# Mirrored cores: one direction of the chunk state left out for four of nine token tiles

## The diff under test

Cores 4 to 7 get the token sequence, the context, the convolution taps, the spatial weights and the directions' parameters mirrored by the host, which mirrors their output back. On every core the first four tiles then lie on the later side, so they count for direction 1 alone. The scan takes 256 columns for tiles 4 to 8 and 128 columns for tiles 0 to 3; VectorE's multiply for direction 0 leaves out the first bank (tiles 0 to 2). The sizes of all inputs stay.

```diff
+ONE_WAY, TWO_WAY = 4, 3
...
-                for c in range(NT):
-                    ins = pe.matmul(PS[:, 6, 0:2 * P].rearrange("p (d e) -> p d e", d=2), btok[:, c, g * P:(g + 1) * P], xw[:, :, c * P:(c + 1) * P],
-                                    start=c == 0, stop=c == NT - 1)
+                for c in range(ONE_WAY, NT):
+                    pe.matmul(PS[:, 6, 0:2 * P].rearrange("p (d e) -> p d e", d=2), btok[:, c, g * P:(g + 1) * P], xw[:, :, c * P:(c + 1) * P],
+                              start=c == ONE_WAY, stop=False)
+                for c in range(ONE_WAY):
+                    ins = pe.matmul(PS[:, 6, P:2 * P], btok[:, c, g * P:(g + 1) * P], xw[:, 1, c * P:(c + 1) * P], start=False, stop=c == ONE_WAY - 1)
...
-                for d in range(2):
-                    dve.tensor_tensor(xw[:, d, :].rearrange("p (b q e) -> p b q e", b=3, e=HD),
-                                      PS[:, 3:6, 0:3 * P].rearrange("p b (q e) -> p b q e", e=HD),
-                                      wt[:, d, m].rearrange("p c l -> p (c l)").rearrange("p (b q) -> p b q", b=3).unsqueeze(3).to_broadcast([P, 3, 6, HD]),
+                for d, b0 in ((0, TWO_WAY // 3), (1, 0)):
+                    n = 3 - b0
+                    dve.tensor_tensor(xw[:, d, b0 * 3 * P:].rearrange("p (b q e) -> p b q e", b=n, e=HD),
+                                      PS[:, 3 + b0:6, 0:3 * P].rearrange("p b (q e) -> p b q e", e=HD),
+                                      wt[:, d, m].rearrange("p c l -> p (c l)").rearrange("p (b q) -> p b q", b=3)[:, b0:, :].unsqueeze(3).to_broadcast([P, n, 6, HD]),
                                       ALU.mult).then_inc(S["xw_ready"], 1)
...
+        back = int(core >= CORES // 2)
+        xl, xc = A(x)[0][flips[back]], A(ctx)[0][flips[back]]
+        place = CORES - 1 - core if back else core
+        t0 = place * P
...
-            t = (core + 1 + s) % CORES * P
+            t = (place + 1 + s) % CORES * P
```

More of the change, by code:

```diff
@@ L1772 @@
     cols = lambda a: A(a).reshape(-1, P).T
-    par = np.concatenate([cols(ada_b), cols(norm_mix_g), cols(norm_mlp_g), cols(ssd_norm_g), cols(cf_ln_g), cols(cf_ln_b), cols(cf_b_dw),
-                          cols(cf_b_pw1), cols(cf_b_pw2), cols(ssd_conv_b), cols(ssd_conv_w), cols(cf_w_dw),
-                          cols(np.repeat(A(ssd_d)[0], HD)), cols(final_norm_g)], axis=1)
+    flips = (slice(None), slice(None, None, -1))
+    par = [np.concatenate([cols(ada_b), cols(norm_mix_g), cols(norm_mlp_g), cols(ssd_norm_g), cols(cf_ln_g), cols(cf_ln_b), cols(cf_b_dw),
+                           cols(cf_b_pw1), cols(cf_b_pw2), cols(ssd_conv_b), cols(A(ssd_conv_w)[0][f]), cols(A(cf_w_dw)[0][f]),
+                           cols(np.repeat(A(ssd_d)[0], HD)), cols(final_norm_g)], axis=1) for f in flips]
     r = np.arange(P)
@@ L1784 @@
         "sgln": np.concatenate([A(sg_ln_g)[0], A(sg_ln_b)[0]]),
-        "sgb": np.ascontiguousarray(A(sg_b)[0][:, (np.arange(WIN) + P - HC) % P]).reshape(-1),
-        "sgw": np.ascontiguousarray(A(sg_w)[0].transpose(2, 0, 1)).reshape(P, -1),
-    }
-    wdt = w_dt.reshape(KT, P, 2 * HEADS).transpose(1, 0, 2).reshape(P, -1)
-    rec = np.concatenate([A(ssd_dt_bias).reshape(-1), A(ssd_a_log).reshape(-1)])
+    }
+    sgb = [np.ascontiguousarray(A(sg_b)[0][:, f][:, (np.arange(WIN) + P - HC) % P]).reshape(-1) for f in flips]
+    sgw = [np.ascontiguousarray(A(sg_w)[0][:, f, f].transpose(2, 0, 1)).reshape(P, -1) for f in flips]
+    wdt = [w_dt.reshape(KT, P, 2, HEADS)[:, :, f].transpose(1, 0, 2, 3).reshape(P, -1) for f in flips]
+    rec = [np.concatenate([A(ssd_dt_bias)[0][f].reshape(-1), A(ssd_a_log)[0][f].reshape(-1)]) for f in flips]
     every = lambda row: np.broadcast_to(row, (P, len(row)))
-    xl, xc = A(x)[0], A(ctx)[0]
     in_maps = []
     for core in range(CORES):
-        t0 = core * P
+        back = int(core >= CORES // 2)
+        xl, xc = A(x)[0][flips[back]], A(ctx)[0][flips[back]]
+        place = CORES - 1 - core if back else core
+        t0 = place * P
         parts, halos = [], []
@@ L1820 @@
         halo = np.concatenate([np.concatenate(halos), win_ok]).astype(np.float32)
-        few = np.concatenate([par, wdt, every(rec), every(halo), tokm.reshape(P, -1), tri[:, 2 * P:]], axis=1)
-        in_maps.append({**shared, "xT": xT, "few": np.ascontiguousarray(few)})
+        few = np.concatenate([par[back], wdt[back], every(rec[back]), every(halo), tokm.reshape(P, -1), tri[:, 2 * P:]], axis=1)
+        in_maps.append({**shared, "xT": xT, "few": np.ascontiguousarray(few), "sgb": sgb[back], "sgw": sgw[back]})
     if "nc" not in _CACHE:
@@ L1826 @@
     res = run_bass_kernel_spmd(_CACHE["nc"], in_maps, core_ids=list(range(CORES)))
-    y = np.concatenate([res.results[core]["out"].transpose(2, 1, 0).reshape(P, D) for core in range(CORES)])
+    y = np.concatenate([res.results[core]["out"].transpose(2, 1, 0).reshape(P, D)[flips[core >= CORES // 2]] for core in range(CORES)])
     return y.reshape(1, TOK, D)
```

## The program it belongs to

```python
def ssd_bidirectional(xs, dt_f, dt_b, a_f, a_b, bm, cm, h0_f, h0_b):
    flip = lambda t: jnp.flip(t, axis=1)
    y_f, h_f = ssd_chunked(xs, dt_f, a_f, bm, cm, h0_f)
    y_b, h_b = ssd_chunked(flip(xs), flip(dt_b), a_b, flip(bm), flip(cm), h0_b)
    return y_f + flip(y_b), h_f, h_b
...
    # ssd_chunked, per chunk of 128 tokens:
    states = jnp.einsum('bcjgn,bcjgrp->bcgrpn', bc, xc * to_end[..., None])
...
for i in range(2):      # layer 0: hybrid mixer (SSD + spatial gating), layer 1: Conformer
    h = h + g1 * mixer_i(modulate(h, ...))
    h = h + g2 * sq_relu_mlp(modulate(h, ...), mlp_w1[i], mlp_w2[i])
return rmsnorm(h, final_norm_g)
```

## Where the time went without the edit

| | us |
|---|---|
| median of 3 runs (lowest, highest) | 759.7 (758.73, 760.18) |
| profiled execution, span of its slowest core | 755.3 |
| spans of the eight cores | 741.3 to 755.3 |
| TensorE busy | 691.1 (92%) |
| VectorE busy | 470.5 (62%) |
| ScalarE busy | 342.2 (45%) |
| state products, line 643, TensorE busy | 34.2 (144 instructions) |
| modulation products on `adar`, line 1276, VectorE busy, and idle before them | 75.5, 38.8 |

### One profiled run, no edit

How to read it: one execution, slowest core, us unless ns; L and a number is a source line. 1 busy time by engine, 2 the same in 40 slices (tenths; PEclk the granted TensorE clock), 3 DMA queues, 4 the chain that set the end, 5 groups by cost and what they waited for, 6 DMA issues and landing times.

```text
span 755.3 us, 12441 instructions; the slowest of 8 cores (741.3 to 755.3 us)
## 1 busy us (share of the span) xinstructions
PE 691.1 (92%) x4371; PEld 617.6 (82%) x4371; DVE 470.5 (62%) x843; ACT 342.2 (45%) x591; POOL 56.2 (7%) x92
## 2 busy tenths in 40 slices
PE   0599999889999979999998999899989978899996
PEld 0255579778899869999998999899989977788885
DVE  2543999787898787436433543331246984588885
ACT  4545566555566468224202111293020015578772
POOL 0000000111110100010010111110000000022000
PEclk9999999989999989999999999999999997999999
DMA  8993010656645654299999999999967601899981
GB/s 256 330 312 123 29 37 29 184 163 161 158 131 156 185 196 164 73 297 344 328 321 351 314 337 348 336 326 346 338 251 237 210 1 58 296 330 342 348 297 29
DMA packets 34796, 171.28 MB, mean 227 GB/s; under 512 B 3728, under 2 KB 7984, under 8 KB 21168
## 3 DMA queue, kind: packets, MB, share of 16 engines
q1 hardware_dynamic: 21696, 125.66, 50.7%
q0 software_dynamic: 11520, 41.95, 16.9%
q10 hardware_dynamic: 1520, 2.89, 1.5%
HBM read 169.93 MB, written 0.54 MB: 226 GB/s over the span
## 4 chain that ended last, share of the span: by engine, by line
PE 69%; DMA 13%; DVE 8%; issue 7%; ACT 2%; SPq 1%; DVEq 0%; ACTq 0%; POOLq 0%
PE PS L804 9%; DMA ring<-units 7%; PE PS L823 6%; PE PS L836 6%; DMA prod<-ada 5%; PE PS L698 5%; PE PS L767 5%; PE PS L643 4%; PE PS L583 3%; PE PS L584 3%; PE PS L585 3%; PE PS L569 3%; PE PS L715 3%; PE PS L791 3%; DVE wtt L1665 3%
## 5 line engine op out<-in xcount | busy, mean ns | idle before, releaser
L1276 DVE SCALAR_TENSOR_TENSOR adar<-adar,csil 128x1024 f32<-128x1024 f32 x62 | 75.5, 1221 | 38.8 <-DMA adar<-ada 38.4
L584 PE MATMUL PS<-u_low,ring_parts 128*128 128x450 f32 x192 | 70.3, 366 | 0.0
L1430 DVE SCALAR_TENSOR_TENSOR arena<-arena,few_s 128x1152 f32<-128x1152 f32 (+1 forms) x88 | 69.3, 850 | 0.6
L1603 DVE SCALAR_TENSOR_TENSOR sm<-PS,mod,sm 128x158 f32<-128x158 f32 (+1 forms) x32 | 11.2, 364 | 85.6 <-PE PS L804 48.3
L487 POOL DMA_DIRECT2D adar<-ada x62 | 32.9, 531 | 411.3 <-DVE adar L1276 313.6
L804 PE MATMUL PS<-big,ring 128*128 128x158 f32 x384 | 54.1, 303 | 3.5 <-ACT zt L1217 3.5
L804 PEld LDWEIGHTS PS<-big,ring 128*128 128x128 f32 x384 | 53.6, 194 | 3.8 <-issue 3.8
L1697 DVE TENSOR_TENSOR w_lo<-ring,w_hi 128x2048 fp32r<-128x2048 f32 x20 | 45.8, 2292 | 11.7 <-ACT w_hi L1200 11.7
L1185 ACT ACTIVATE wd<-sm 128x158 f32<-128x158 f32 (+1 forms) x32 | 9.3, 319 | 82.3 <-DVE sm L1603 82.2
L1200 ACT ACTIVATE w_hi<-ring 128x2048 fp32r<-128x2048 f32 x20 | 38.4, 1921 | 17.4 <-PE PS L823 6.6
L791 PE MATMUL PS<-xsw,ring 128*128 128x158 f32 x288 | 39.3, 297 | 0.0
(11 more groups left out here) (304 smaller groups left out, 1560.7 us busy)
## 6 DMA issues: line engine op xcount, KB each, us to landing
ring<-units SPq DMA_DIRECT2D x77, 1024.0 KB, 10.1
adar<-ada POOLq DMA_DIRECT2D x62, 512.0 KB, 6.2
big<-units SPq DMA_DIRECT2D x28, 1024.0 KB, 9.7
prod<-ada POOLq DMA_DIRECT2D x18, 512.0 KB, 15.3
big<-xT SPq DMA_DIRECT2D x8, 675.0 KB, 11.9
ring<-units SPq DMA_DIRECT2D x8, 512.0 KB, 5.1
abc<-acsD SPq DMA_DIRECT2D x8, 316.0 KB, 5.3
prod<-wb SPq DMA_DIRECT2D x2, 512.0 KB, 26.0
```

What stands on the lines that cost most here:

```text
L584: pe.matmul(PS[:, b, 0:SEG], w_high[:, k, :], low, start=False, stop=False)
L1276: dve.scalar_tensor_tensor(out=w, in0=w, scalar=1.0, in1=csil[:, :], op0=ALU.mult, op1=ALU.mult, accum_out=mod[:, t:t + 1]).then_inc(S["ad ...
L1430: ins = dve.scalar_tensor_tensor(out=dst, in0=src, scalar=w, in1=dst, op0=ALU.mult, op1=ALU.add)
```

## On the chip

The kernel now needs 1.1% less time.

| | before | after |
|---|---|---|
| median, us (lowest, highest) | 760.2 (758.7, 763.7), 5 runs | 752.1 (751.7, 755.1), 5 runs |
| ratio, 95% interval | | 0.989 (0.986 to 0.993): 8.2 us less, between 5.5 and 10.9 |
| profiled execution: time; span of its slowest core | span 755.3 | 752.1; 750.3 |
| spans of the eight cores in it | 741.3 to 755.3, mean 748.7 | 736.9 to 750.3, mean 745.0 |
| TensorE, VectorE, ScalarE busy | 691.1, 470.5, 342.2 | 684.5, 466.9, 342.2 |

The account below looks back on a forecast made before the run. TensorE was taken to set the pace from 156 to 266 us, with a DMA-bound stage behind. Gains of 4.25 + 0.85 + 0.45 = 5.55 us gave a forecast of 754.2 us, between 751.5 and 757.3 us.

Parts of the forecast that it names:

- A scan 0.85 us shorter, priced by the turnings: TensorE's state products: 10 wide and 8 narrow instructions, 2.16 + 0.88 = 3.04 us against 3.89 us, 0.85 us less.
- Scans 0 to 4 count, 4.25 us: State sums ahead of the end of the last X projection: all five savings count, 5 x 0.85 = 4.25 us.
- Scan 5 is hidden behind the load of the second gating weights: State sum for pair 5: it runs in the shadow of an 8.39 us load, so its saving is lost.
- Scan 6 counts, 0.85 us: State sum for pair 6: its saving counts in full, 0.85 us.
- Scan 7 counts nothing: State sum for pair 7: ahead of loads filling the DMA engines, chain over a load at 332.15 us; given nothing.
- VectorE's multiply, 0.45 us at turning 1: VectorE's multiply: one of two instructions loses a third, 0.45 us, on the chain once, at 152.77 us.
- The rival, VectorE as the pace of the X stage and no gain: X stage: VectorE, held by modulation loads, sets the pace; time stays about 759.3 us; chance of within 0.2% is 0.08.
- The gain lasts to the end: Stage behind, taken as DMA-bound with the same bytes: it begins earlier by what TensorE gained, so the gain lasts.

## Review

### Why the prediction was right in the main, and which steps missed

Here a scan is the state sum for one pair of heads, scan 0 to scan 7 in order, and turning n the transposes for pair n. A stretch is the time between the starts of two groups of TensorE's instructions, as the mean over the eight cores of one profiled execution. The change was timed twice: 8.2 us less in the first comparison, and 6.6 us less in the second, against 16 runs of the kernel before.

**Main cause.** The time fell because TensorE's sum of chunk states takes 3.05 us for a pair of heads instead of 3.89 us: eight of 18 instructions have 128 columns in place of 256, 0.111 us in place of 0.216 us each. TensorE set the pace from 156 us until the first gate projection, but for the load of the second gating weights and a few short waits. With TensorE's half of the change alone the kernel took 756.9 us against 762.0 us, and the mean over the cores of the spans fell by 6.0 us, where the whole change gave 6.3 us; with VectorE's half alone it took 761.1 us, a ratio of 0.999 (0.997 to 1.002).

**A scan 0.85 us shorter, priced by the turnings, which are 128 columns wide.** Right: 0.84 us. The Trainium skill, "TensorE: Matmul & The Clock Gate", section "Wait — 56ns, not 53.3ns?", has back-to-back matmuls at the full clock spaced by their columns divided by the clock, plus about 2.5 ns. The trace agrees with the proportion, half the columns for 0.111 against 0.216 us. That page of the Trainium skill opens with bf16 matmuls; each float32 instruction here takes about twice what its rule gives for the columns (0.056 and 0.109 us, an estimate from that page of the Trainium skill).

**Scans 0 to 4 count, 4.25 us.** Right: their stretches are 4.28 us shorter in the first trace of the change and 4.04 us in the second. They do not share it evenly. Scan 0's stretch lost 1.27 us, not 0.85, and spread from 20.9 to 23.7 us over the cores, by how much of it ran at the lower clock. The other four lost 3.0 us of the 3.4 us possible; on three of eight cores TensorE waited for VectorE's multiply at turning 6 as well as at turning 1, where on one core it did before.

**Scan 5 is hidden behind the load of the second gating weights.** Right. The load starts when the last X projection lets its buffer go, and the scan stands behind that. ScalarE turns the landed weights into parts before it copies the states, so TensorE stands idle ahead of the entry products behind the scan (line 655). In the kernel before it did so on all eight cores, for 0.9 to 3.6 us, behind scans of full length, so a shorter scan can only lengthen the wait: after the change it is 1.8 to 5.7 us. This is the slowest core of the kernel before (timeline, start us, us; idle time in brackets):

```profile
268.56 4.05 PE L643 MATMUL PS<-xw,btok 128*128 128x256 f32 x18
272.55 1.30 PE L651 MATMUL PS<-wtt,xwin 79*64 79x158 f32 x16
277.16 1.39 PE L655 MATMUL PS<-bcw,st 128*128 128x158 f32 x4 [3.32 <-ACT st L1016]
```

The stretch stayed at 9.5 to 9.6 us. With scan 5 alone put back to its old length it was 10.34 us, against 10.30 us with scan 7 put back instead, both at a lower clock; it varies more than that from one profile to the next.

**Scan 6 counts, 0.85 us.** It gave 0.58 us, on all cores. ScalarE's copy of the states came late for the shorter scan: on the slowest core the scan ends at 295.2 us, ScalarE is at other work until 296.1 us, and the copy starts at 296.14 us, the entry products behind it at 296.67 us. This wait is new, 0.2 us and once on each core. With the narrow products left out altogether the stretch got no shorter, and the wait grew to 1.1 us.

**Scan 7 counts nothing, as it stands ahead of loads that fill the DMA engines.** This is the step that failed. The stretch of scan 7 gave the full 0.84 us. With scan 7 alone put back that stretch was 0.71 us longer than with scan 5 alone put back. The prediction took a long load in the chain of waits, begun at 332.15 us, for a wall that an earlier TensorE only runs into sooner. But the chain of the kernel before reads differently when its neighbours are taken with it (320 to 350 us):

```profile
327.77 4.32 PE PS L715 x32
332.09 0.02 issue
332.11 0.02 SPq L443
332.12 0.03 issue
332.15 14.02 DMA ring<-units
346.17 0.25 issue
346.42 3.60 PE PS L715 x25
```

The load began when TensorE was done with a buffer at 332.09 us, 15 us behind the end of scan 7. It is released by TensorE and so moves with it. The loads that fill the DMA engines do so too. In the kernel before the engines had next to nothing to move up to 312 us, one load began at 313.43 us, and they were full behind the end of scan 7 at 317.24 us (windows; the last three numbers are the granted clock, the DMA share and GB/s):

```profile
308.00:312.00 4.00, 4.00 (x36) 4.00 (x35) 2.85 (x3) 1.82 (x3) 0.00 (x0) 1.00 0.02 4
320.00:324.00 4.00, 4.00 (x36) 4.00 (x35) 2.59 (x6) 0.39 (x1) 0.00 (x0) 1.00 0.93 236
```

ScalarE issues the first of four loads 0.23 us behind the end of scan 7, on all eight cores before and after. On the slowest core before, then on the slowest after, where scan 7 ends at 309.03 us:

```profile
317.47 0.65 ACTq L1146 DMA_DIRECT2D sm<-xT  x1
```

```profile
309.25 0.65 ACTq L1151 DMA_DIRECT2D sm<-xT  x1
```

The wall moves with the scan. Nor was the stretch behind it bound by DMA, as the prediction had it: TensorE worked on while the loads flew, and from the first gate projection to the spatial gating it was idle for gate weights 0.54 us on the mean of the cores before (1.2 us on the slowest) and 0.56 us after. That stretch took 37.7 us before and 37.8 us after; in other profiles with the same code there it took from 37.5 to 38.9 us, so its length alone could not have told. The same reading was right for scan 5, where the load begins ahead of the scan, and wrong here, where it begins behind it.

**VectorE's multiply, 0.45 us at turning 1.** Not seen. The multiply's two instructions did get shorter, from 2.61 to 2.20 us, but turning 1 starts at 153.8 us before and 153.9 us after on the mean of the cores. One core's start differs from another's by 5 us, by the loads of modulation weights ahead of it. With VectorE's half alone the kernel was 0.5 us faster, between 2.3 us faster and 1.1 us slower.

**The rival, VectorE as the pace of the X stage and no gain.** It didn't come, but was near. The prediction had VectorE's lead of 2.2 us shrink to just above zero, and so it did: at turning 6 VectorE's multiply ended 2.5 us ahead of TensorE's arrival before, on the mean of the cores, and 0.5 us after (1.0 us in the second trace of the change). At turnings 2 to 5 it had 3.4 to 3.6 us before and keeps 1.4 to 2.6 us. When each scan lost its four narrow products too, 0.88 us more, turning 1 to turning 6 gained 2.6 of 4.4 us, and waits for VectorE, of 0.2 to 0.9 us each, appeared at the projections of all cores. The Trainium skill's "Perfetto Trace Analysis", section "Optimization Strategies", advises to work on whatever TensorE waits for. These new waits name VectorE as that.

**The gain lasts to the end.** In the main yes, 6.3 to 6.6 us at the end in the second comparison. In the first pair of traces 1.4 us of the 5.2 us were gone behind the first gate projection. Traces with the same code there spread as much: from the first gate projection to the end took 426.5 us before, 427.9 us after, and 428.7 us with only VectorE's half, where nothing was gained ahead. So a give-back of 1 us can't be told from chance.

The forecast of 754.2 us was 5.5 us of gain; 8.2 us (5.5 to 10.9) and 6.6 us (4.3 to 8.9) were measured. The steps as measured come to 4.28 + 0.58 + 0.84 = 5.7 us. That the forecast sum is so near is in part luck: 0.45 us for the multiply and 0.27 us of scan 6 were counted that did not come, and the 0.84 us of scan 7 was left out. The rest, 0.9 us of the second figure and 2.5 us of the first, is not explained by a stretch of the trace; the intervals leave room for chance.

### What to carry to other kernels

Price a shorter instruction by one of the same width elsewhere in the trace, then count only the places ahead of the release that the chain of waits goes through. A load in the chain is a wall only if it was issued ahead of the place that gets shorter; look for what stands right before the load, and if that is the same engine, further on, then the load moves along. Before taking a second slice off the same engine look at the lead of the one that feeds it, which here fell from 2.5 to 0.5 us at its tightest place.

### What the runs showed of the hardware

Within the stretches above, the lower clock appears behind the wait at turning 1. On the slowest core of the kernel before TensorE was idle from 149 to 154 us and was granted 0.58 of 2.4 GHz from 153 to 156 us and 0.50 (1.2 GHz) from 156 to 159 us; on core 0 after the change, idle for 3.5 us, it was granted 1.00 throughout, and on core 7, idle for 3.3 us, 0.57 from 152 to 155 us:

```profile
150.00:153.00 3.00, 0.00 (x0) 0.00 (x0) 3.00 (x6) 2.99 (x5) 0.53 (x1) 1.00 0.79 243
153.00:156.00 3.00, 1.74 (x9) 1.77 (x10) 3.00 (x3) 2.85 (x4) 0.00 (x0) 0.58 0.75 173
156.00:159.00 3.00, 3.00 (x10) 2.55 (x10) 2.48 (x5) 0.69 (x2) 0.58 (x2) 0.50 0.23 56
```

These are windows of the kernel before, with the busy time of TensorE, its weight load, VectorE, ScalarE and GpSimd, then the granted clock, the DMA share and GB/s. Whether such a wait is followed by the lower clock differs from core to core, and for how long; this moves scan 0's stretch by up to 2.8 us, three times what the change takes from it.

The same kernel before took 762.0 us at a mean granted clock of 0.974 and 789.2 us on another occasion, when all its cores had 0.90 to 0.92. A change of 6 us can only be told by runs taken side by side.
